# Converting 16 of 21 weight blocks during the first tile of a hybrid encoder layer

### What is the reference?

```python
z = x @ w_in + b_in                      # columns: pool input u | conv value a | conv gate g
v = a * jax.nn.sigmoid(g)
mix = jnp.concatenate([pool_mixer(u_ext, ...),    # trailing means over 2/4/8/16 rows, then w_pool
                       conv_mixer(v_ext, ...)],   # causal depthwise conv, width 31, LayerNorm, swish
                      axis=-1)
h = layer_norm(DN_ALPHA * x + mix @ w_out + b_out, ln1_g, ln1_b)
f = jnp.square(jax.nn.relu(h @ w_up)) @ w_down    # D_MODEL 1024, D_FF 4096
y = layer_norm(DN_ALPHA * h + f, ln2_g, ln2_b)
```

### Which lines change?

Only the first five blocks (w_in and w_out) are converted in the first stage. The 16 others are converted by steps placed in the first tile: loads 0 and 1 are issued by SyncE after the tile's input load; step k casts a whole block on ScalarE, issues its store from ScalarE, and issues load k+2. There are two fp32 buffers, laid over rb (used from up on), and two bf16 ones, laid over the second tile's X. Steps 0 to 7 stand beside the conv, 8 and 9 behind A2, 10 to 15 behind the first six column groups of A3; after A4 four engines wait for the last two stores.

```diff
+            NP1 = 5
-            for b in range(NBLK):
+            for b in range(NP1):
...
+        scr_tok = {b: scr_done[b] for b in range(NP1)}
...
                     blk = self.order[j]
+                    sp.wait_tok(scr_tok[blk])
                     sp.op(lambda e: e.dma_start(out=wring[s_][:], in_=wscr[blk]), writes=[b_wring[s_]], sem=s_wring[s_])
...
+        sf_all = rb[:].rearrange("p a n -> p (a n)").bitcast(F32)
+        sbf_all = XB[1][:].rearrange("p a n -> p (a n)").bitcast(BF16)
+        SF = [sf_all[:, i * 4096:(i + 1) * 4096] for i in range(2)]
+        SBF = [sbf_all[:, i * 4096:(i + 1) * 4096] for i in range(2)]
...
+        def p2_load(k):
+            b = NP1 + k
+            if b >= NBLK:
+                return
+            src, a, n = blk_src[b]
+            sp.op(lambda e: e.dma_start(out=SF[k % 2].rearrange("p (a n) -> p a n", a=a), in_=src),
+                  writes=[b_SF[k % 2]], sem=s_ld2[k % 2])
+
+        def p2_step(k):
+            b = NP1 + k
+            if b >= NBLK:
+                return
+            act.op(lambda e: e.copy(out=SBF[k % 2], in_=SF[k % 2]), reads=[b_SF[k % 2]], writes=[b_SBF[k % 2]])
+            scr_tok[b] = act.op(lambda e: e.dma_start(out=wscr[b], in_=SBF[k % 2]), reads=[b_SBF[k % 2]], sem=s_st2[k % 2])
+            p2_load(k + 2)
+
+        def p2_barrier():
+            for b in range(NBLK - 2, NBLK):
+                for q in (act, dve, pe, pool):
+                    q.wait_tok(scr_tok[b])
...
         items.append(("xload", tiles[0]))
+        items.append(("p2_load", 0))
+        items.append(("p2_load", 1))
         items.append(("A1", tiles[0]))
         tiles.append(stile)
         items.append(("xload", tiles[1]))
-        items += [("conv", tiles[0], 4 * KC), ("A2", tiles[0]), ("A3", tiles[0]), ("A4", tiles[0])]
+        NP2 = NBLK - 5
+        for k in range(8):
+            items.append(("conv", tiles[0], 16))
+            items.append(("p2_step", k))
+        items.append(("A2", tiles[0]))
+        items.append(("p2_step", 8))
+        items.append(("p2_step", 9))
+        for mc in range(8):
+            items.append(("A3g", tiles[0], mc))
+            if 10 + mc < NP2:
+                items.append(("p2_step", 10 + mc))
+        items.append(("A4", tiles[0]))
+        items.append(("p2_barrier",))
```

More of the change, by code:

```diff
@@ L203, in pload @@
                       writes=[b_stg_f[s_]], sem=s_ld[s_])
-            for b in range(min(NS, NBLK)):
+            NP1 = 5
+            for b in range(min(NS, NP1)):
                 pload(b)
-            for b in range(NBLK):
+            for b in range(NP1):
                 s_ = b % NS
@@ L217, in build @@
                 scr_done.append(tok)
-                if b + NS < NBLK:
+                if b + NS < NP1:
                     pload(b + NS)
@@ L442, in hist_store @@
             return sp.op(lambda e: e.dma_start(out=dst_dram, in_=hist_io[0:n, :]), reads=[b_hist_io], sem=misc_sem())
+        sf_all = rb[:].rearrange("p a n -> p (a n)").bitcast(F32)
+        sbf_all = XB[1][:].rearrange("p a n -> p (a n)").bitcast(BF16)
+        SF = [sf_all[:, i * 4096:(i + 1) * 4096] for i in range(2)]
+        SBF = [sbf_all[:, i * 4096:(i + 1) * 4096] for i in range(2)]
+        b_SF = [Buf(), Buf()]
+        b_SBF = [Buf(), Buf()]
+        s_ld2 = [Sem(nc, stack, f"d_p2ld{i}", 16) for i in range(2)]
+        s_st2 = [Sem(nc, stack, f"d_p2st{i}", 16) for i in range(2)]
+        def p2_load(k):
[16 more added lines that the diff above has]
+                    q.wait_tok(scr_tok[b])
         xcnt = [0]
@@ L766, in build @@
                 hist_zero()
+            elif kind == "p2_load":
+                p2_load(it[1])
+            elif kind == "p2_step":
+                p2_step(it[1])
+            elif kind == "p2_barrier":
+                p2_barrier()
             elif kind == "hist_swap":
```

### Where does the old version spend its time?

How to read it: one execution, slowest core, us unless ns; L and a number is a source line. 1 busy time by engine, 2 the same in 40 slices (tenths; PEclk the granted TensorE clock), 3 DMA queues, 4 the chain that set the end, 5 groups by cost and what they waited for, 6 DMA issues and landing times.

```text
span 3725.1 us, 46224 instructions; the slowest of 8 cores (3706.5 to 3725.1 us)
## 1 busy us (share of the span) xinstructions
PE 2843.8 (76%) x13236; PEld 1302.2 (35%) x13236; DVE 2156.5 (58%) x3392; ACT 1961.1 (53%) x3288; POOL 177.5 (5%) x190
## 2 busy tenths in 40 slices
PE   0011598988888798889798888879897989888693
PEld 0010243433333333334343433333343434333343
DVE  1108485765657584948576565748494756656412
ACT  1120556556464746565655646464657556464634
POOL 0001010101010100001010101010000101010000
PEclk9995798999999998999899898999899999999795
DMA  9971052434333333425243333333342433333345
GB/s 282 266 223 57 27 181 97 159 118 143 114 143 129 126 132 110 154 91 181 102 158 114 136 123 128 127 132 129 108 172 91 170 113 136 116 123 125 116 145 196
DMA packets 120772, 511.37 MB, mean 137 GB/s; under 512 B 8746, under 2 KB 42282, under 8 KB 72145
## 3 DMA queue, kind: packets, MB, share of 16 engines
q1 hardware_dynamic: 108257, 452.77, 35.6%
q10 hardware_dynamic: 12272, 55.65, 4.0%
HBM read 452.55 MB, written 55.82 MB: 136 GB/s over the span
## 4 chain that ended last, share of the span: by engine, by line
issue 32%; PE 28%; DVE 14%; ACT 12%; DMA 6%; SPq 4%; POOL 4%; ACTq 1%; DVEq 0%; POOLq 0%
PE bank L350 24%; DVE sb_acc L570 8%; SPq L202 4%; POOL sb_ptmp L532 4%; PE bank L384 2%; ACT sb_btmp L370 2%; ACT sb_X L635 2%; DMA sb_wring<-wscr 2%; DMA yp<-sb_ytok 2%; ACT sb_ytok L700 1%; ACT sb_hb L633 1%; DVE sb_tmp L414 1%; DMA sb_stg_f<-w_up 1%; DVE sb_X L612 1%; PE bank L387 1%
## 5 line engine op out<-in xcount | busy, mean ns | idle before, releaser
L570 DVE SCALAR_TENSOR_TENSOR sb_acc<-sb_vext,sb_params,sb_acc 128x512 f32<-128x512 f32 (+1 forms) x2040 | 1296.3, 715 | 0.0
L350 PE MATMUL bank<-sb_rb,sb_wring 128*128 128x512 bf16 (+1 forms) x4352 | 923.1, 372 | 15.1 <-DMA sb_wring<-wscr 15.0
L350 PE MATMUL bank<-sb_hb,sb_wring 128*128 128x512 bf16 (+1 forms) x4352 | 901.3, 367 | 35.8 <-DMA sb_wring<-wscr 16.2
L350 PEld LDWEIGHTS bank<-sb_hb,sb_wring 128*128 128x128 bf16 x4352 | 408.9, 98 | 522.3 <-issue 43.5
L350 PEld LDWEIGHTS bank<-sb_rb,sb_wring 128*128 128x128 bf16 x4352 | 412.3, 99 | 512.2 <-issue 43.3
L370 ACT CAST sb_btmp<-sb_X 128x512 bf16<-128x512 f32 (+1 forms) x272 | 160.1, 589 | 606.3 <-DVE sb_X L665 483.6
L350 PE MATMUL bank<-sb_xT,sb_wring 128*128 128x512 bf16 (+1 forms) x1632 | 385.0, 400 | 123.4 <-ACT sb_tmp L508 93.5
L648 ACT ACTIVATE sb_rtmp<-bank 128x512 f32<-128x512 f32 (+1 forms) x544 | 311.5, 573 | 235.1 <-PE bank L350 233.8
L649 ACT ACTIVATE sb_rb<-sb_rtmp 128x512 bf16<-128x512 f32 (+1 forms) x544 | 329.6, 606 | 51.5 <-ACT sb_rtmp L648 2.2
L384 PE MATMUL bank<-sb_btmp,sb_ones_bf 128*128 128x512 bf16 (+1 forms) x340 | 139.3, 410 | 276.8 <-ACT sb_btmp L370 262.8
L483 PE MATMUL bank<-sb_ident,sb_xtok 128*128 128x128 f32 (+1 forms) x520 | 96.9, 331 | 326.8 <-DMA sb_xtok<-xp 256.8
(11 more groups left out here) (60 smaller groups left out, 2057.4 us busy)
## 6 DMA issues: line engine op xcount, KB each, us to landing
sb_wring<-wscr SPq DMA_DIRECT2D x357, 1024.0 KB, 4.9
sb_xtok<-xp SPq DMA_DIRECT2D x64, 512.0 KB, 9.0
yp<-sb_ytok ACTq DMA_DIRECT2D x64, 512.0 KB, 2.7
wscr<-sb_stg_b ACTq DMA_DIRECT2D x21, 1024.0 KB, 10.8
sb_stg_f<-w_up SPq DMA_DIRECT2D x8, 2048.0 KB, 40.5
sb_stg_f<-w_down SPq DMA_DIRECT2D x8, 2048.0 KB, 32.8
sb_stg_f<-w_in SPq DMA_DIRECT2D x3, 2048.0 KB, 17.1
sb_stg_f<-w_out SPq DMA_DIRECT2D x2, 2048.0 KB, 37.3
```

What stands on the lines that cost most here:

```text
L350: ins = pe.eng.matmul(out_ap, l, r, start=(i == 0), stop=(i == n - 1))
L570: dve.op(lambda e: e.scalar_tensor_tensor(out=acc[:, c, 0:T], in0=vext[:, c, k:k + T], scalar=wk, in1=acc[:, c, 0:T], op0=ALU.mult, op1=AL ...
```

### What were the times without the change?

| what | before |
|---|---|
| median of 3 runs | 3719.71 us |
| the profiled execution | 3726.2 us, span 3725.1 us |
| PE (TensorE) busy | 2843.8 us, 76% |
| DVE (VectorE) busy | 2156.5 us, 58% |
| ACT (ScalarE) busy | 1961.1 us, 53% |
| DMA | 511.37 MB, mean 137 GB/s |
| cores | 3706.5 to 3725.1 us, granted clock 0.911 to 0.917 of full |

### What did the forecast say?

It took the conversion in front to be bound by DMA. Front 197 us gained, less 7 in A1, 8 for steps 8 and 9 and 56 in A3, gave 126 us gained and 3594 us, range 3560 to 3635 us.

### What happened to the run time?

Change in run time: -2.5%.

The change is faster: 3631.61 us (median of 10 runs) against 3722.46 us for the kernel before in the same comparison, a ratio of 0.9752 with a 95% interval from 0.974 to 0.9764. That is 91 us.

What follows compares the result with a forecast made beforehand.

Steps and rivals of the forecast that it cites:

- Why A3 grew: In the first tile's output projection, ScalarE waits in order for each load of steps 10 to 15, 12.5 us each.
- The front: Conversion before the first tile: with five blocks it should end near 55 us, not 252, so 197 us leave.
- A1: First tile's input projection: runs from 55 to about 110 us, 7 us longer, its weights queueing behind loads 0 and 1.
- Beside the conv: Steps 0 to 7, at 12 to 14 us a block, end near 190 us, inside the first tile's conv.
- A3: First tile's output projection: six steps take 75 us in place of 19 us, so it grows by about 56 us.
- the two casts behind A2: Steps 8 and 9, after A2 in the first tile, find their data there and cost 8 us of ScalarE.
- the wait for the last stores: Barrier after A4 of the first tile: adds little, because the last store lands during A4.
- the later tiles: Tiles after the first keep their work and should keep their time.
- The rival: Conversion steps: loads take 41.1 us with two in flight, a step 22 us, the kernel 3730 us; given little weight.

### Why was the prediction right, and which terms were off?

The prediction said that the conversion in front is bound by DMA and costs about 12 us a block, that the 16 late blocks leave the front, that eight of them are free beside the conv, that two more cost only their casts behind A2, and that the last six are paid again in A3 (the output projection), for a net gain of 126 us and a time of 3594 us in a range from 3560 to 3635. Measured are 91 us and 3631.6 us. The mechanism is the one that the runs show. The size held only just, and with some luck: the time lies 3.4 us inside the upper end, and the three terms that were off all erred to the same side.

**The main cause.** All 16 blocks left the front, which shortened it by 187.0 us, but only the eight beside the conv came free. The conv keeps VectorE busy for 79 us while the DMAs had nothing to do; with eight blocks there the share of the DMAs rose from 0.00 to 0.90 with no growth of that stretch (111.3 to 111.9 us). The others were paid again, in part or whole: two whose loads ran at the end of the conv and whose casts stand behind A2 lengthened the stretch of A2 by 6.9 us, the six in A3 lengthened that of A3 from 17.8 to 84.4 us. With 13 blocks converted in front and only eight beside the conv, the second tile began 87.8 us earlier than in the kernel before; with the whole change, 93.5 us earlier. By the ratios of the whole kernels these eight brought 72 of the 92 us.

**Why A3 grew: right.** The prediction had ScalarE wait in A3 for each load at the pace of the DMAs. With the fp32 loads of the last six steps left out, casts and stores kept, that stretch took 33.5 and not 84.4 us, and the kernel 42 us less. But it is not mainly the order on ScalarE that costs: with the six steps behind A3 and not between its groups the ratio was 0.9753, against 0.9752. By the code the last block must be through before the first tile's up, because the buffers of the conversion lie where up and the second tile write; the DMAs (share 0.95) set when that is. Other buffers might move this deadline; no run tried that.

**The front: 197 us expected, 187.0 measured.** The prediction's own row has the 16 blocks take 190 us (62 to 252 us), but its sum took 252 - 55 = 197, with a new end of the stage "near 55" for which it gave no working. The first copy of input moved from 253.5 to 66.5 us. The fifth block takes as long to reach as before: its cast begins at 56.35 us, and at 57.29 us in the kernel before, where more loads stood behind it. In both kernels 11 to 14 us pass, on every core, from the start of the stage's last cast to the first copy, for the last store and the input's own load, and they don't shrink with the number of blocks.

**A1: 7 us expected, 19.1 measured.** The step "its weights queue behind loads 0 and 1" named the right mechanism and was sized too low: all 4 MB stood in front of them in SyncE's queue, and TensorE waited 17.45 us. With the three weight loads issued first, the stretch took 9.6 and not 29.3 us (10.2 in the kernel before) and loads 0 and 1 still came in time.

**Beside the conv: right, with nothing to spare.** The eight steps were to end near 190 us. The stage in front and A1 ended later than expected, and the eighth cast ended at 210.5 us, 0.6 us before the conv's result was cast.

**A3: 56 us expected, 66.6 measured.** The sum set six loads at 12.5 us, 75 us, in place of 19. On core 2 the stretch took 83.2 us: 14.8 to the first cast, 5 x 12.35 = 61.7 to the last, and 6.6 from there to the end of A3's sums. So the pace was as forecast; what the sum left out is mainly the last 6.6 us, the last cast and the groups of A3 behind it. A first wait of 14.8 and not 12.5 us adds 2.3.

**Not seen by the prediction: the DMAs run dry in A2.** A step issues the load after next, and the loads that were in flight when A2 began had landed before its end, while the two steps that issue the next ones stood behind it: the DMA share was 0.08 between 225 and 238 us, and the first of the six casts began 19.0 us after the one before. With those two steps moved into A2, A2 and A3 together took 99.3 and not 119.6 us in the trace. What this brings for the whole kernel was not settled (ratio 0.9715, interval 0.9515 to 0.9915).

**Confirmed:** the two casts behind A2 cost 6.9 us (8 forecast), the wait for the last stores didn't lengthen A4 (18.0 us, 18.2 before), and the later tiles kept their time (3275.0 and 3277.5 us). The rival, that a load takes its 41.1 us with two in flight as well and a block 22 us, fell: loads landed in 19.5 us while blocks passed at 10.6 to 12.35 us.

The three terms make up 10 + 12 + 11 = 33 of the 126 - 91 = 35 us of the miss.

### What carries over to other kernels?

Work that was moved out of the prologue was gained here only as far as its own resource, the DMAs, had idle time before the deadline: count how many pieces fit beside the long stretch of another engine (here eight of 16), take the rest as paid again at the same pace, and add what stands behind the last piece. Ask what sets the deadline: here the place of the buffers, not the first use of the data. Issue first what the next stage waits for, and the prefetches behind it. Where a step of an in-order engine releases the next load, its place in the program is also the place of that load: put it where the DMAs would otherwise run dry, even in the middle of another stage.

### What did the runs show of the hardware that was not expected?

- Two loads in flight kept the pace of four: w_up blocks came every (147.51 - 68.50) / 7 = 11.3 us in the kernel before with four loads in flight, and every (206.90 - 153.82) / 5 = 10.6 us in the one after with two, beside the conv, between the starts of the casts. In A3 it was 12.35 us; there the DMAs carried two 1 MB ring loads as well, which may be the difference. No run changed the depth alone.
- One cast of 128x4096 took 3.60 us, two of 128x2048 take 2 x 1.90 us.
- The mean granted clock of TensorE fell, from 0.914 on both dies to 0.899 and 0.897 of full, although the kernel is faster: in the first stage, where TensorE does nothing, the records show 1.00, and that stage is now short; in the conv, where it is also idle but has worked before, they show 0.50, the lower of its two levels, and in the stretched A3 a mean of 0.60. The full clock outlasted the wait of 17.45 us in A1: the records show 1.00 from 80 to 94 us, where TensorE was idle, and the 96 matmuls right behind it took 22.95 us, 239 ns each. A mean over a span with idle parts doesn't tell how fast the work ran.
